# A decoder block on one core: the order of the high-weight and low-weight passes inside a projection unit

## The diff under test

A new function `unit_by_part` stands in for `unit` in the rolled up units, in the down units and in the mixer's input projection units. It runs the four high-weight matmuls of every feature tile, then waits for the low weight, then runs the two low-weight matmuls of every feature tile. The wait ahead of a unit is for `hi_done` in place of `split_done`. The waits for `h_lo` stay ahead of each tile, now in the high-weight loop. `s5_chunks` goes ahead of tile 4 of its unit in place of tile 3. The number of matmuls, their shapes and the weight loads stay as they were.

```diff
@@ -2000,6 +2000,24 @@
             mm = nc.tensor.matmul
             cnt = {"norm": 0}

+            def unit_by_part(w_pair, bank, n, a_hi, a_lo, low_at, wait_k=None):
+
+                w_hi, w_lo = w_pair
+
+                for kk in range(n):
+                    if wait_k:
+                        wait_k(kk)
+                    for i, a in enumerate((a_hi, a_lo)):
+                        for s in range(2):
+                            mm(ps[:, bank + s, 0:HALF], w_hi[:, kk * P:(kk + 1) * P], a[:, kk, part(s)],
+                               start=(kk == 0 and i == 0), stop=False)
+                pe.wait_ge(split_done, low_at)
+                for kk in range(n):
+                    for s in range(2):
+                        last = mm(ps[:, bank + s, 0:HALF], w_lo[:, kk * P:(kk + 1) * P], a_hi[:, kk, part(s)], start=False,
+                                  stop=(kk == n - 1))
+                last.then_inc(unit_used, 1)
+
             def unit(w_pair, bank, n, a_hi, a_lo, wait_k=None):

                 w_hi, w_lo = w_pair
@@ -2129,9 +2147,9 @@
             def ffn(f, u0, hb, yb):
                 def up(u, h, c, wait_k=None):

-                    pe.wait_ge(split_done, u + c + 3)
+                    pe.wait_ge(hi_done, u + c + 1)
                     pe.wait_ge(h_ready if c % 2 else a_ready, h + c // 2 + 1)
-                    unit(ring(u0 + c), 2 * c, KD, xh, xl, wait_k)
+                    unit_by_part(ring(u0 + c), 2 * c, KD, xh, xl, u + c + 3, wait_k)

                 for p, n in enumerate(PARTS):
                     if p == 0 and f == 0:
@@ -2151,9 +2169,9 @@
                     u0 += 2 * n
                     def down(u, y, c):

-                        pe.wait_ge(split_done, u + 3)
+                        pe.wait_ge(hi_done, u + 1)
                         pe.wait_ge(y_evac, y + 1)
-                        unit(ring(u0 + c), 2 * c, n, hh, hl, (lambda kk: pe.wait_ge(h_lo, hb + kk + 1)) if c == 0 else None)
+                        unit_by_part(ring(u0 + c), 2 * c, n, hh, hl, u + 3, (lambda kk: pe.wait_ge(h_lo, hb + kk + 1)) if c == 0 else None)

                     if p < 2:
                         with pe.Fori(0, KD // 2) as i:
@@ -2456,9 +2474,9 @@
             enter(0, 2 * KD)
             for i in range(4, M_END):
                 u = MIX_BASE + i
-                pe.wait_ge(split_done, u + 3)
+                pe.wait_ge(hi_done, u + 1)
                 pe.wait_ge(t_evac, i - 3 if i < 6 else i - 1)
-                unit(ring(u), 2 * (i % 2), KD, xh, xl, (lambda kk: s5_chunks() if kk == 3 else None) if i == 5 else None)
+                unit_by_part(ring(u), 2 * (i % 2), KD, xh, xl, u + 3, (lambda kk: s5_chunks() if kk == 4 else None) if i == 5 else None)
                 for f in after.get(i, ()):
                     f()
```

## What the kernel has to compute

```python
D_MODEL, D_FF = 1024, 2816
def swiglu(x, w1, w3, w2):
    return (jax.nn.silu(x @ w1) * (x @ w3)) @ w2
def block(x, ...):
    x = x + 0.5 * rmsnorm(swiglu(rmsnorm(x, norm_g[0]), ffn1_w1, ffn1_w3, ffn1_w2), norm_g[1])
    mo, st = mixer(rmsnorm(x, norm_g[2]), w_in, ...)      # begins with proj = h @ w_in, ends with cat @ w_out
    x = x + rmsnorm(mo, norm_g[3])
    x = x + 0.5 * rmsnorm(swiglu(rmsnorm(x, norm_g[4]), ffn2_w1, ffn2_w3, ffn2_w2), norm_g[5])
    return x, st
```

## Where the time went without the edit

| what | value |
|---|---|
| time, median of 3 (lowest to highest) | 1092.03 us (1091.72 to 1094.19) |
| profiled execution: its own time / its span | 1093.36 us / 1091.6 us |
| PE busy / PEld busy | 1077.3 us (99%) / 1063.7 us (97%) |
| DVE busy / ACT busy / POOL busy | 535.3 us / 358.4 us / 94.7 us |
| chain that ended last, PE's share | 95%, of which line 2012 is 77% |
| mean granted TensorE clock | 0.998 |

### One profiled run, no edit

The page is one execution under the profiler, slowest core; times in us unless marked ns, Lnnn a source line. Parts: engine busy times, 40 slices in busy tenths (PEclk is TensorE's granted clock), DMA queues, the critical chain, the costliest instruction groups (busy, mean ns, idle before and its releaser), DMA issues.

```text
span 1091.6 us, 21585 instructions
## 1 busy us (share of the span) xinstructions
PE 1077.3 (99%) x8945; PEld 1063.7 (97%) x8945; DVE 535.3 (49%) x929; ACT 358.4 (33%) x527; POOL 94.7 (9%) x169
## 2 busy tenths in 40 slices
PE   8999999999999999999999999999999999999998
PEld 7999999999999999898999999999999999999997
DVE  6444533433223369775557787743323333324346
ACT  5322113222132345411447643532212222122232
POOL 0000715910000000340000000000000000000000
PEclk9999999999999999999999999999999999999999
DMA  7222323232322241133421234133232323222232
GB/s 241 94 79 94 84 90 92 82 96 78 96 78 79 76 140 35 43 95 119 137 62 59 59 116 148 40 97 95 79 96 78 96 78 96 80 94 84 80 87 83
DMA packets 30338, 99.13 MB, mean 91 GB/s; under 512 B 3652, under 2 KB 6084, under 8 KB 30152
## 3 DMA queue, kind: packets, MB, share of 16 engines
q1 hardware_dynamic: 30280, 98.33, 28.9%
HBM read 93.58 MB, written 4.74 MB: 90 GB/s over the span
## 4 chain that ended last, share of the span: by engine, by line
PE 95%; DVE 2%; ACT 1%; issue 1%; DMA 0%; SPq 0%; DVEq 0%; ACTq 0%
PE ps L2012 77%; PE ps L2037 6%; PE ps L2106 3%; PE ps L2480 2%; PE ps L2124 1%; PE ps L2044 1%; PE ps L2049 1%; DMA x<-xT 0%; PE ps L2304 0%; PE ps L2263 0%; PE ps L2254 0%; PE ps L2271 0%; PE ps L2395 0%; DVE wl L1019 0%; PE ps L2330 0%
## 5 line engine op out<-in xcount | busy, mean ns | idle before, releaser
L1019 DVE TENSOR_TENSOR wl<-raw,wh 128x1024 fp32r<-128x1024 f32 (+1 forms) x145 | 178.5, 1231 | 409.7 <-ACT wh L563 408.8
L2012 PE MATMUL ps<-xh,wh 128*128 128x272 f32 x1616 | 336.5, 290 | 2.7 <-DVE wl L1019 1.7
L2012 PE MATMUL ps<-xl,wh 128*128 128x272 f32 x1616 | 334.2, 288 | 0.0
L2012 PE MATMUL ps<-xh,wl 128*128 128x272 f32 x1616 | 333.3, 288 | 0.0
L563 ACT CAST wh<-raw 128x1024 fp32r<-128x1024 f32 (+1 forms) x145 | 150.5, 1038 | 427.4 <-PE ps L2012 424.7
L2012 PEld LDWEIGHTS ps<-xh,wh 128*128 128x128 f32 x1616 | 253.3, 188 | 3.9 <-DVE wl L1019 2.2
L2012 PEld LDWEIGHTS ps<-xl,wh 128*128 128x128 f32 x1616 | 254.5, 189 | 0.0
L2012 PEld LDWEIGHTS ps<-xh,wl 128*128 128x128 f32 x1616 | 253.4, 189 | 0.0
L2012 PE MATMUL ps<-hh,wh 128*128 128x272 f32 x608 | 126.4, 289 | 0.5 <-DVE hl L1040 0.5
L2012 PE MATMUL ps<-hl,wh 128*128 128x272 f32 x608 | 125.4, 287 | 0.0
L2012 PE MATMUL ps<-hh,wl 128*128 128x272 f32 x608 | 125.3, 287 | 0.0
(11 more groups left out here) (483 smaller groups left out, 1179.7 us busy)
## 6 DMA issues: line engine op xcount, KB each, us to landing
raw<-w SPq DMA_DIRECT2D x118, 512.0 KB, 3.5
raw<-win SPq DMA_DIRECT2D x25, 512.0 KB, 3.6
raw<-w SPq DMA_DIRECT2D x16, 384.0 KB, 3.1
raw<-wout SPq DMA_DIRECT2D x8, 512.0 KB, 3.6
o_yT<-x SPq DMA_DIRECT2D x8, 272.0 KB, 2.2
cs<-cT SPq DMA_DIRECT2D x4, 516.0 KB, 4.5
o_sC<-cs SPq DMA_DIRECT2D x4, 516.0 KB, 6.4
x<-xT SPq DMA_DIRECT2D x3, 544.0 KB, 7.9
```

What stands on the lines that cost most here:

```text
L1019: V.tensor_tensor(wl[par][:, 0:cols], raw[par][:, 0:cols], wh[par][:, 0:cols].bitcast(F32), ALU.subtract).then_inc(split_done, 1)
L2012: last = mm(ps[:, bank + s, 0:HALF], w[:, kk * P:(kk + 1) * P], a[:, kk, s * HALF:(s + 1) * HALF], start=(kk == 0 and i == 0), stop=(kk == ...
```

## Measured

The kernel now needs 0.81% more time.

The kernel after takes 1101.49 us (median of 4, 1100.05 to 1103.25) against 1092.14 us before (median of 4): a ratio of 1.0081, 95% interval 1.0069 to 1.0094, or 7.5 to 10.3 us more.

A forecast was written before the change was run, and what follows sets the result against it. TensorE bounds the kernel, busy for 1077.3 of 1091.6 us. A loss of 7.3 us (4.8 and 2.5) less a gain of 1.8 us (1.3 and about 0.5) made it 5.5 us slower: 1097.5 us, range 1094.5 to 1102.5 us.

The forecast's parts named there:

- parts of eight tiles: First down unit of four such parts: TensorE reaches the last hidden tile early and waits about 1.2 us; 4.8 us lost.
- parts of six: Two parts with six tiles: the 0.49 us wait for the hidden part grows by 1.26 us each; 2.5 us lost.
- the low passes cannot fill the gap: In the waits for the hidden part, low passes cannot run, since the loop over the high ones holds the queue.
- the mixer gains 1.3 us and no more: Mixer unit 5: chunk matmuls need copies ending at 453.37, so move only from 454.71 to about 453.4; 1.3 us gained.
- The other waits for a low weight: Waits for a low weight besides that at mixer unit 5: they sum to about 0.5 us of gain.
- an added wait per unit stays hidden: The wait added per unit should stay hidden, as the waits between units are.
- their number stays: The number of matmuls stays, so what counts is where the new order makes TensorE wait more or less.
- a half clock: New gaps could bring back the granted clock of 0.50, up to 1.5 us each; hence the range's longer upper side.
- a way to a smaller loss: Full clock at unit 5 gives 1.6 us back; if also only six-tile parts lose, about 1091 us; chance of faster 0.06.

## Review

### Why the prediction was right, and which term it left out

The main cause, stated outright: the kernel is slower because, with all high passes first, TensorE reaches the last hidden tile of a part's first down unit before that tile is made, and then stands idle. Idle time of the weight loads put down to the low hidden part rose from 1.0 us in two places to 8.5 us in six. With only the down units that carry this wait (the first of each pair) back in the old order the kernel took 1093.44 us in place of 1101.49 us; with only these in the new order it took 1100.06 us against 1092.25 us. The forecast was 1097.5 us, with a range of 1094.5 to 1102.5 us.

Point by point:

- Forecast: in parts of eight tiles the last tile is reached after 28 matmuls in place of 42, so TensorE waits about 1.2 us, in four parts. This held: the trace shows 1.30 us at the first of them, and the steps between the two traces are 1.24 to 1.34 us. The chain that makes the tile (the last up unit's end, ScalarE's cast of a weight, VectorE's subtraction for it, then gate product, cast and subtraction for the hidden tile) takes as long as before, 4.7 us from the down unit's first matmul. Only the consumer came sooner.
- Forecast: in parts of six the wait of 0.49 us grows by 1.26 us, in two parts. This held: 1.75 us. Together the loss was forecast as 7.3 us, and the idle time grew by 7.5 us.
- Forecast: the low passes cannot fill the gap. This held. The high and low weights of that unit were both ready long before, but the low passes stand behind the wait in TensorE's queue. The Trainium skill, "TensorE: Matmul & The Clock Gate", section "The mechanism", says that matmuls start and end in program order, "strict FIFO, no reordering". The trace agrees: no matmul ran between 111.84 us and 112.92 us, though seven tiles of low passes had all their inputs.
- Forecast: the mixer gains 1.3 us and no more, since the copies hold the chunk matmuls. This held: these waited 1.26 us for the copies, and the gain was 1.28 us. It rests on one thing more, not named in the forecast: the next unit also starts on its high weight. After the change that unit starts at 466.78 us, and its weight split begins only at 466.67 us. Where only the first down units had the new order, TensorE waited another 1.26 us there for the low weight.
- The other waits for a low weight were taken as 0.5 us; 0.42 us came back, in one place.
- Forecast: an added wait per unit stays hidden. This held: with that wait alone in the up units the kernel took 1092.52 us against 1092.25 us, and eight up units took 48.00 us as before.
- The term left out was the time of the matmuls themselves. The forecast said that their number stays, and reckoned as if their total time stayed. In the up units it did not: in the second part of the first SwiGLU eight took 48.21 us in the new order against 48.00 us, 0.026 us each; over the six runs of up units the splits fall behind by 2.3 us, and with the mixer by about 2.6 us. With the new order and no wait inside, the eight took 48.22 us, so it is the order. The time lies in the high passes and not at the seam between high and low. In one up unit of after, 32 high passes take 4.02 us (191.86 less 187.84), 125.6 ns each, and the 16 low passes 2.00 us, 125.0 ns each, as the average of the old order there. The down units take 6.02 to 6.03 us in either. Why a high pass of the up units costs more in the new order was not tried and stays open.

The starts in that up unit of after, with the start of the next unit:

```profile
187.84 0.41 PE L2012 MATMUL ps<-xh,wh 128*128 128x272 f32 x2
...
191.86 2.16 PE L2017 MATMUL ps<-xh,wl 128*128 128x272 f32 x16
193.86 0.41 PE L2012 MATMUL ps<-xh,wh 128*128 128x272 f32 x2
```

The sum with that term is 7.5 + 2.6 - 1.3 - 0.4 = 8.4 us, inside the measured 7.5 to 10.3 us; the forecast's 5.5 us was short mainly by that term. The measured 1101.49 us lies near the top of the range, which the forecast had left long for a half clock. That did not come, and the missing term used the room in its place: that the time still fell inside the range was in this part luck, since a range as long above the forecast as below it (3 us) would have ended at 1100.5 us.

The half clock, which the forecast allowed for on its upper side, did not come after any of the six new gaps: the granted clock over the whole profiled execution after is 1.000. Windows of before behind its 1.51 us of idle in the mixer (first fence), and of after behind two of the new gaps and in the mixer's unit 5 (second fence; the stretch and its length, PE, PEld, DVE, ACT and POOL busy with their instructions, the granted clock, the DMA share and GB/s):

```profile
452.00:455.50 3.50, 3.50 (x26) 3.25 (x29) 3.40 (x4) 2.65 (x6) 2.05 (x3) 0.54 0.49 150
452.30:455.70 3.40, 3.40 (x28) 3.15 (x30) 3.26 (x5) 2.35 (x6) 2.25 (x3) 0.50 0.42 145
```

```profile
112.92:116.00 3.08, 3.08 (x24) 3.08 (x25) 2.56 (x16) 0.27 (x1) 0.00 (x0) 1.00 0.32 125
382.97:386.00 3.03, 3.03 (x24) 3.03 (x25) 0.00 (x0) 1.36 (x3) 0.00 (x0) 1.00 0.20 81
455.26:458.00 2.74, 2.27 (x16) 2.05 (x16) 1.98 (x3) 2.73 (x3) 0.00 (x0) 1.00 0.11 12
```

The clock was at its upper level (1.00, 2.4 GHz) behind both gaps, where TensorE had worked without a pause up to them. It was at its upper level in unit 5 too. The forecast had named this as a way to a smaller loss, with another 1.6 us back. That did not come: the chunk matmuls still waited for the copies, and the mixer gained 1.28 us in all.

### What to carry to other kernels

Putting last the passes that need a late operand helps only where that operand was being waited for; here the waits for a low weight were about 2 us in all. The same reordering makes the unit run through its other operand faster, by a third here (28 matmuls ahead of the last tile in place of 42), so look up when the last piece of that operand is made, and keep the slow order in the unit that follows its producer. A margin of 0.6 us ahead of a wait, which costs nothing and stands in no list of waits, is the number to look for.

### What the runs showed of the hardware that was not expected

- The order of equal matmuls changes their rate a little: in the second part of the first SwiGLU 48 matmuls of 272 columns, each with its weight load, took 6.00 us with high, high, low by tile and 6.026 us with all high passes first, on the same operands. After the change eight units took 0.21 to 0.29 us longer in each of the six runs of up units; with the first down units put back, one of the six runs showed only 0.10 us.
- A stretch at half clock cost nothing in these traces. In before, TensorE ran at a granted clock of 0.50 for 3.4 us behind 1.51 us of idle. Where only the first down units were changed, and where only a wait was added in the up units, the same idle (1.52 us) was followed by the full clock, and TensorE then waited 1.26 us for the low weight of the next unit: the splits behind it came at the same distance from before as ahead of it, to 0.04 us.
- The same idle in the same place can thus be followed by either clock level from one run to another.
